# Values as weights in the sparse heads of a hybrid attention layer

**Profile.** One profiled execution on the slowest core, in us unless ns is written; L12 is line 12 of the kernel. 1 busy time (PEld: TensorE's weight loads), 2 busy tenths in 40 slices (PEclk: granted clock), 3 DMA queues, 4 the chain that ended last, 5 costly groups with the idle time before them and its releaser, 6 DMA issues.

```text
span 1786.1 us, 24094 instructions
## 1 busy us (share of the span) xinstructions
PE 1627.8 (91%) x9055; PEld 1354.4 (76%) x9055; DVE 744.1 (42%) x1751; ACT 547.9 (31%) x1134; POOL 402.2 (23%) x335
## 2 busy tenths in 40 slices
PE   5699999983889889998986999999999999999996
PEld 2587898982554655565644999999999999999995
DVE  0613999996445554555345022131230321312205
ACT  1735322212344454454446111211112212211112
POOL 0511111110111011011015423223122232322314
PEclk9999999995689899999877999999999999999998
DMA  8310466426223343242134211020111110211006
GB/s 261 95 42 25 121 215 206 142 75 190 80 78 85 107 120 107 80 118 66 44 105 127 71 48 47 25 69 23 47 47 47 47 47 23 59 35 47 0 1 118
DMA packets 148568, 146.95 MB, mean 82 GB/s; under 512 B 12125, under 2 KB 129182, under 8 KB 148490
## 3 DMA queue, kind: packets, MB, share of 16 engines
q1 hardware_dynamic: 147258, 141.46, 26.7%
q0 software_dynamic: 1232, 4.46, 1.4%
HBM read 126.60 MB, written 19.29 MB: 82 GB/s over the span
## 4 chain that ended last, share of the span: by engine, by line
PE 73%; DVE 16%; issue 3%; ACT 3%; DMA 2%; POOL 2%; SPq 1%; POOLq 0%; DVEq 0%; ACTq 0%
PE S L1900 29%; DVE scrap L1309 11%; PE T L1915 10%; PE PJ L1823 7%; PE PJ L1864 5%; PE PJ L1915 5%; PE PJ L1668 4%; PE S L1770 4%; PE T L1748 2%; DMA ada_more<-in_w_ada 1%; PE S L1687 1%; DVE sc L1478 1%; PE S L1777 1%; DVE ob L1462 1%; ACT aT L1099 1%
## 5 line engine op out<-in xcount | busy, mean ns | idle before, releaser
L1900 PE MATMUL S<-h2h,gh 128*128 128x352 f32 (+1 forms) x1056 | 346.7, 328 | 2.0 <-DVE top L1555 2.0
L1900 PE MATMUL S<-h2h,gl 128*128 128x352 f32 (+1 forms) x1056 | 346.1, 328 | 0.0
L1900 PE MATMUL S<-h2l,gh 128*128 128x352 f32 (+1 forms) x1056 | 345.9, 328 | 0.0
L1580 DVE TENSOR_TENSOR hv<-sg,S 128x352 f32<-128x352 f32 (+1 forms) x66 | 35.2, 533 | 496.4 <-ACT sg L1222 496.4
L1900 PEld LDWEIGHTS S<-h2h,gh 128*128 128x128 f32 x1056 | 198.9, 188 | 2.6 <-issue 2.2
L1900 PEld LDWEIGHTS S<-h2l,gh 128*128 128x128 f32 x1056 | 199.5, 189 | 0.4
L1900 PEld LDWEIGHTS S<-h2h,gl 128*128 128x128 f32 x1056 | 198.7, 188 | 0.0
L1309 DVE TENSOR_SCALAR_CACHE_REDUCE scrap<-work,cand 128x384 uint8<-128x384 f32 (+6 forms) x217 | 177.9, 884 | 1.1
L1478 DVE CUSTOM_DVE_ANT_0 sc<-S,ering 128x128 f32<-128x128 f32 (+8 forms) x144 | 104.3, 725 | 163.5 <-PE S L1777 97.3
L1668 PE MATMUL PJ<-hTh,wh 128*128 128x352 f32 (+3 forms) x504 | 168.1, 334 | 0.0
L1668 PE MATMUL PJ<-hTh,wl 128*128 128x352 f32 (+3 forms) x504 | 165.6, 329 | 0.0
(11 more groups left out here) (205 smaller groups left out, 2572.7 us busy)
## 6 DMA issues: line engine op xcount, KB each, us to landing
graw<-in_w_gu SPq DMA_DIRECT2D x44, 512.0 KB, 4.9
ada<-in_w_ada SPq DMA_DIRECT2D x20, 1024.0 KB, 7.5
draw<-in_w_down SPq DMA_DIRECT2D x22, 512.0 KB, 3.2
wraw<-in_w_in SPq DMA_DIRECT2D x20, 512.0 KB, 5.3
q_scratch<-qst SPq DMA_DIRECT2D x8, 544.0 KB, 2.9
xin<-in_x_p SPq DMA_DIRECT2D x8, 512.0 KB, 3.6
ada_more<-in_w_ada SPq DMA_DIRECT2D x4, 1024.0 KB, 12.0
xt<-in_x_p SPq DMA_DIRECT2D x8, 512.0 KB, 4.5
```

The lines of the kernel that those rows point to most:

```text
L1900: last = pe.matmul(S[u % 2][:, 512 * part:512 * part + n], wp[:, slot, k, 128 * part:128 * part + 128], hp[:, k, c0:c0 + n], start=(k == 0 ...
```

**Starting point.**

| what | value |
|---|---|
| time, median of 3 (lowest, highest) | 1786.33 us (1783.03, 1789.03) |
| the profiled execution's own time | 1787.95 us |
| its span in the profile | 1786.1 us |
| TensorE matmul busy over the span | 1627.8 us (91%) |
| VectorE / ScalarE / GpSimd busy | 42% / 31% / 23% |
| first and last product with the values (L1864) | 423.6 us, 927.9 us |
| TensorE / VectorE / ScalarE busy, 700 to 750 us | 44.24 / 27.96 / 24.12 us of 50 |

**Reference program.**

```python
def dsa_attn(q, k, v, qi, ki, wi, qpos, kpos, topk, tab):
    ...
    s = jnp.einsum('bqgnd,bqkgd->bqgnk', qg, kg)
    ...
    s = jnp.where(ok[:, :, None, None, :], s + bias, NEG_INF)
    p = jax.nn.softmax(s, axis=-1)
    o = jnp.einsum('bqgnk,bqkgd->bqgnd', p, vg)
    return o.reshape(B, Tq, DSA_WIDTH)
...
    o = jnp.concatenate([od, os_], axis=-1)
    return o.astype(h.dtype) @ w_out, new_rows
```

**Patch.** In the sparse steps the product is taken the other way round. The values (64 columns) are now the weights and the turned probabilities are the moving operand; the two maps write the lower and the upper 64 partitions of `PJ[0]`, alternating block by block. The output of a step so comes out with the head's width on the partitions, as `oT` wants it, and ScalarE copies it from `PJ[0]` to `oT`; the transpose of the head output, its bank in the rotation of `T` and VectorE's read of `PJ[0]` go for these steps. The division by the row sums is done before: VectorE scales the probabilities in `sc` in the slot after the exponentials, map by map, behind the bias of the newest step, and TensorE's transposes wait for that (`scaled`) instead of for the exponential.

```diff
--- before.py
+++ after.py
@@ -182,7 +182,7 @@
         T_ORDER += prob_groups(_s - 2)
     if tie_stage(_s, 1):
         T_ORDER += eq_groups(tie_stage(_s, 1))
-    if _s >= 3:
+    if _s >= 3 and not sparse(_s - 3):
         T_ORDER += [("o", _s - 3)]
 T_ORDER += [("f", t, half) for t in range(NT) for half in range(2)]
 T_INDEX = {k: i for i, k in enumerate(T_ORDER)}
@@ -394,6 +394,7 @@
         biased = sem("biased")
         exp_done = sem("exp_done")
         combined = sem("combined")
+        scaled = sem("scaled")
         pv_done = sem("pv_done")
         o_read = sem("o_read")
         o_squared = sem("o_squared")
@@ -559,6 +560,10 @@
 
             return sum(-(-nkeys(u) // 512) for u in TOPK_TILES if u < t) + min(q, (nkeys(t) - 1) // 512) + 1
 
+        def scaled_count(s, m):
+
+            return 8 * (s // 8) + 2 * (s % 8 - 4) + m + 1
+
         def diff_count(s):
 
             return 4 * (s // 8) + min(s % 8 + 1, 4)
@@ -1117,11 +1122,15 @@
             def head_out(s):
 
                 t, i, r, _ = step(s)
+                if sparse(s):
+
+                    act.wait_ge(pv_done, s + 1)
+                    act_copy(oT[:, t % 2, i, 0:r], PJ[0][:, 0:r]).then_inc(o_read, 1)
+                    return
                 bank = t_wait_full(act, ("o", s))
                 if i == 0 and t >= 2:
                     act.wait_ge(m_done, 2 * (t - 1))
-                gain = {} if sparse(s) else {"scale": subln[:, 0:1]}
-                act_copy(oT[:, t % 2, i, 0:r], bank[:, 0:r], **gain).then_inc(freed(("o", s)), 1)
+                act_copy(oT[:, t % 2, i, 0:r], bank[:, 0:r], scale=subln[:, 0:1]).then_inc(freed(("o", s)), 1)
 
             def out_out(t, half):
 
@@ -1487,29 +1496,31 @@
                         nc.vector.scalar_tensor_tensor(out=sc[0:r, s % 3, 0, 0:n], in0=sc[0:r, s % 3, 1, 0:n],
                                                        scalar=rlam[0:r, s % 4:s % 4 + 1], in1=sc[0:r, s % 3, 0, 0:n],
                                                        op0=ALU.mult, op1=ALU.subtract).then_inc(combined, 1)
-                if 2 <= slot < NSTEPS + 2:
+                    if 1 <= slot <= NSTEPS and sparse(slot - 1):
+
+                        s = slot - 1
+                        _, _, r, n = step(s)
+                        p = sc[0:r, s % 3, m, 0:n]
+                        nc.vector.tensor_scalar(p, p, rinv[0:r, s % 4, m:m + 1], None, ALU.mult
+                                                ).then_inc(scaled, 1)
+                if 2 <= slot < NSTEPS + 2 and not sparse(slot - 2):
 
                     s = slot - 2
                     t, i, r, _ = step(s)
                     dve.wait_ge(pv_done, s + 1)
-                    if s >= 2:
+                    if i >= 2:
                         t_wait_full(dve, ("o", s - 2))
-                    if sparse(s):
-                        for m in range(2):
-                            last = nc.vector.tensor_scalar(ob[0:r, s % 2, 64 * m:64 * m + 64],
-                                                           PJ[0][0:r, 64 * m:64 * m + 64],
-                                                           rinv[0:r, s % 4, m:m + 1], None, ALU.mult)
-                        last.then_inc(o_read, 1)
-                    else:
-                        nc.vector.tensor_scalar(ob[0:r, s % 2, :], PJ[0][0:r, 0:128], rinv[0:r, s % 4, 0:1], -1.0,
-                                                ALU.mult, ALU.mult).then_inc(o_read, 1)
-                        dve.wait_ge(o_read, s + 1)
-                        if diff_count(s) > 1:
-                            dve.wait_ge(o_squared, diff_count(s) - 1)
-                        nc.vector.tensor_tensor_reduce(out=obj[0:r, :], in0=ob[0:r, s % 2, :],
-                                                       in1=ob[0:r, s % 2, :], scale=1.0, scalar=0.0, op0=ALU.mult,
-                                                       op1=ALU.add, accum_out=oss[0:r, s % 2:s % 2 + 1]
-                                                       ).then_inc(o_squared, 1)
+                    elif t:
+                        t_wait_full(dve, ("o", s - 6))
+                    nc.vector.tensor_scalar(ob[0:r, s % 2, :], PJ[0][0:r, 0:128], rinv[0:r, s % 4, 0:1], -1.0,
+                                            ALU.mult, ALU.mult).then_inc(o_read, 1)
+                    dve.wait_ge(o_read, s + 1)
+                    if diff_count(s) > 1:
+                        dve.wait_ge(o_squared, diff_count(s) - 1)
+                    nc.vector.tensor_tensor_reduce(out=obj[0:r, :], in0=ob[0:r, s % 2, :],
+                                                   in1=ob[0:r, s % 2, :], scale=1.0, scalar=0.0, op0=ALU.mult,
+                                                   op1=ALU.add, accum_out=oss[0:r, s % 2:s % 2 + 1]
+                                                   ).then_inc(o_squared, 1)
                 t = tile_at(slot, 13)
                 if t is not None:
                     gated(t)
@@ -1740,7 +1751,7 @@
                 _, s, m, q = key
                 t, _, r, _ = step(s)
                 if sparse(s):
-                    pe.wait_ge(exp_done, 2 * s + m + 1)
+                    pe.wait_ge(scaled, scaled_count(s, m))
                 else:
                     pe.wait_ge(combined, diff_count(s))
                 bank = t_wait_free(pe, key)
@@ -1817,8 +1828,9 @@
                     pe.wait_ge(m_out, 2 * t + half)
                 if half == 0 and t + 1 in TOPK_TILES:
                     pe.wait_ge(rank_read, rank_count(t + 1, 1))
-                for i in range(8 * t, 8 * t + 8):
+                for i in range(8 * t, 8 * t + 4):
                     t_wait_freed(pe, ("o", i))
+                pe.wait_ge(o_read, 8 * t + 8)
                 for k in range(KB):
                     last = pe.matmul(PJ[1][0:r, :], oT[:, t % 2, k, 0:r], wout[:, k, 512 * half:512 * half + 512],
                                      start=(k == 0), stop=(k == KB - 1))
@@ -1833,14 +1845,11 @@
                     transpose_probs(key)
                 if tie_stage(slot, 1):
                     turn_equals(tie_stage(slot, 1))
-                if 3 <= slot < NSTEPS + 3:
+                if 3 <= slot < NSTEPS + 3 and not sparse(slot - 3):
 
                     s = slot - 3
                     r = rows_of(s // 8)
-                    if sparse(s):
-                        pe.wait_ge(o_read, s + 1)
-                    else:
-                        pe.wait_ge(o_ready, diff_count(s))
+                    pe.wait_ge(o_ready, diff_count(s))
                     bank = t_wait_free(pe, ("o", s))
                     pe.transpose(bank[:, 0:r], ob[0:r, s % 2, :], ident[0:r, 0:r]).then_inc(filled(("o", s)), 1)
                 if 2 <= slot < NSTEPS + 2:
@@ -1856,13 +1865,18 @@
                         pe.wait_ge(ld_v[t % 2], 32 * (t // 2 + 1))
                     elif i == 0:
                         pe.wait_ge(ld_vfix, 96)
-                    for m in range(2 if sparse(s) else 1):
-                        out = PJ[0][0:r, 64 * m:64 * m + 64] if sparse(s) else PJ[0][0:r, 0:128]
-                        c, e = (512 + 64 * ((i - 4) // 2), 64) if sparse(s) else (128 * i, 128)
-                        for j, (o, w) in enumerate(blocks):
-                            vt_ = j if t < 8 else 8 + j
-                            last = pe.matmul(out, aT[0:w, m, j, 0:r], vsb[0:w, vt_, c:c + e],
-                                             start=(j == 0), stop=(j == len(blocks) - 1))
+                    for j, (o, w) in enumerate(blocks):
+                        vt_ = j if t < 8 else 8 + j
+                        edge = dict(start=(j == 0), stop=(j == len(blocks) - 1))
+                        if sparse(s):
+
+                            c = 512 + 64 * ((i - 4) // 2)
+                            for m in range(2):
+                                last = pe.matmul(PJ[0][64 * m:64 * m + 64, 0:r], vsb[0:w, vt_, c:c + 64],
+                                                 aT[0:w, m, j, 0:r], **edge)
+                        else:
+                            last = pe.matmul(PJ[0][0:r, 0:128], aT[0:w, 0, j, 0:r],
+                                             vsb[0:w, vt_, 128 * i:128 * i + 128], **edge)
                     last.then_inc(pv_done, 1)
                 if out_half(slot):
                     out_projection(*out_half(slot))
```

**Effect.** The kernel now needs 4.5% more time.

The changed kernel takes 1866.74 us (median of 4, 1865.83 to 1867.62) against 1787.68 us of the kernel before (median of 4 runs): a ratio of 1.0452, 95% interval 1.0423 to 1.0482. It is slower by 79 us.

What follows compares the result with a forecast made beforehand. TensorE's nearly always busy attention stage was taken to set the pace. Some 32 slots at 1.6 us more, savings included, make 51 us; nine products give back 1 us each: net +42 us, 1828 us, range 1800 to 1866.

Steps and rivals of the forecast that it cites:

- 42 us of loss: Attention stage: 51 us from some 32 waiting slots, less 1 us each from nine products behind a differential head.
- some 50 us of work saved: TensorE, attention stage: 38 us from halved sparse values products and 12 us from 36 removed sparse head transposes.
- The next product waits for the copy, behind both exponentials: Attention slots: TensorE's next product waits for ScalarE's copy emptying its bank, beginning 3.9 us later in the slot shown.
- its 32 slots: Attention stage: some 32 waiting slots, four per tile, leaving out the last tile; together 51 us.
- The sparse products fall by half, as the two column halves overlap: Sparse values products on TensorE: 64-column weights in two column halves overlap, saving half of 76.7 us, 38 us.
- 1.6 us more per slot: Waiting attention slots: next scores start near 605.0 instead of 603.4, with both savings included.
- the slot that the forecast worked out: Attention slot with scores ending at 599.07 and copy at 603.05; product claimed to start 3.9 us later, taking 1.0 us.
- VectorE has room for the scalings: VectorE, sparse slots: two added scalings, bounded by the combine's 0.88 us for 640 keys, fit in its room.
- The rival that the halves don't overlap: Sparse values products: without overlap of column halves 38 us come on top, near 1866 us; no separate chance given.
- The rival that idle time swallows most of the wait: Attention slots: existing idle time and shorter products leave some 25 us of wait, giving 1761 us; chance of faster 0.09.

**Why the change made the kernel slower, and where the forecast of 1828 us fell short.**

The main cause is the place of one instruction in ScalarE's list. Before, VectorE emptied the product's bank soon after the product. After, ScalarE does it with a copy that stands behind both exponentials of the newest step, which need that step's scores and biases; so TensorE's next product waits for the whole chain from scores to exponentials. The trace after has 109 us of this wait in 35 places. With the copy alone moved to the head of the slot, and all else as changed, the kernel took 1747.09 us instead of 1866.74 us, 2.1% faster than before (ratio 0.9791, 0.976 to 0.9822). With a wait for the same exponentials alone added to the kernel before, it took 1923.94 us (one run) instead of 1785.17 us. The turned product is a gain; the place of the copy turns it into a loss.

The forecast was 42 us of loss: the new wait, less the idle time that it would swallow, less some 50 us of work saved. 79 us were measured. Point by point, as the forecast put it:

- **"The next product waits for the copy, behind both exponentials": right.** The direction, the wait and its 32 slots were as forecast; three short waits in the last tile came on top. One slot was priced at 3.9 us of wait, and it measured 4.13 us; but that slot is among the longer ones, and the mean of the 35 is 3.1 us.
- **"The sparse products fall by half, as the two column halves overlap": right.** At the full granted clock 16 instructions of 128 moving columns take 1.09 us on the two halves, where before 16 of 64 moving columns behind 128 columns of weights took 1.90 us (and 16 of 128 moving columns 1.95 us, so the weights set that pace). The new form takes 0.53 ns for a moving column, against 0.88 ns in the output projection with its 128 columns of weights; so the halves do overlap. The Trainium skill, "TensorEngine Tiling (Array Packing)", Performance Considerations, names this swap of the stationary and the streaming operand with two column tiles where the streaming operand has at most 64 columns; the trace agrees, with 1.09 against 1.90 us. With the copy moved ahead, TensorE's busy time over the whole kernel is 51 us below that of before (1576.9 against 1627.8 us), close to the 50 us that the forecast gave to products and transposes; part of the 51 us is a better clock (0.93 against 0.89 in the stage).
- **"1.6 us more per slot", the wait in it: two sizes wrong that cancelled.** The arithmetic took one slot for all 32: 3.9 us of wait in each, 125 us, where the trace has 109; and in each 1.3 us of idle time that was already there, ahead of transposes that waited for a copy to `oT`, swallowing part of it, some 40 us. The whole trace before has only 19.0 us of that idle time, and the trace after still has 19.1 us. So little was swallowed: TensorE's idle time grew by 100 us against 109 us of new wait. In its own terms the forecast had some 90 us more idle time (42 us, and the 50 us of work saved), so on this side it came out near by luck.
- **The clock was not in the sum: the step that failed.** The forecast priced the work behind the wait at its old pace, and so counted on 50 us less of it; TensorE's busy time fell by 21 us only. Where the granted clock fell to 0.50 in a wait, the work behind it ran at 1.2 GHz: the same 16 instructions took 1.98 us instead of 1.09, eight transposes 1.92 us instead of 1.09. In the slot that the forecast worked out, the product began about as long after the scores as forecast, but took 1.98 us instead of the 1.0 us assumed, and from scores to scores the slot took 9.3 us instead of 7.3 us. Against the kernel with the copy moved ahead, the changed kernel's busy time is 30 us longer with the same instructions, at a granted clock of 0.83 instead of 0.93 in the stage. Of the 37 us that the forecast lacks, some 10 are idle time and nearly 30 are this slower work.
- **"VectorE has room for the scalings": right.** Without the scaling the kernel took 1861.61 us, 5 us less than with it; the intervals of the two ratios overlap, so even that is not shown to be the scaling's.
- **The rival that the halves don't overlap, near 1866 us**, named nearly the measured time for the wrong reason: they do overlap. The rival that idle time swallows most of the wait, faster than before, fails by the 100 us of idle time.

So against the kernel with the copy moved ahead stand 90 us of idle time and 30 us of slower work, 120 us, less the 38 us that the turned product is worth by itself (1785.17 less 1747.09): 82 us by this sum, 79 us measured.

**What to carry to other kernels.**

When a change hands the emptying of a PSUM bank to another engine, look at what stands ahead of it in that engine's list in the same turn of the loop: the bank is free when that list comes to it, not when the data is there. Price the wait over all slots from the trace, and count idle time that may swallow it by its total in the trace, not by one slot. Then add the work behind the wait at the lower clock: with a wait alone added to the kernel before, TensorE's busy time grew by 69 us and its idle time by 67 us.

**What the runs showed of the hardware that was not expected.**

Waits of 2.5 us on average, 5.3 us at most, in 33 places (82.6 us in all) were enough to bring the mean granted clock of the attention stage from 0.89 (504 us) to 0.77 (635 us) when a wait alone was added to the kernel before, in a stage where TensorE still is busy for four fifths of the time (512.97 of 635.30 us). The fall can begin within the wait itself: around one wait of 3.47 us the clock was 1.00 in the 2 us ahead of it, 0.86 in the next 2 us, 0.50 after.

The length of a wait does not settle what it costs. Behind a wait of the same 2.72 us, the same product of 20 instructions took 1.31 us in the changed kernel, at a granted clock of 1.00, and 2.40 us in the kernel without the scaling, at 0.50. What made the difference no run shows.

```profile
693.94 1.31 PE L1875 MATMUL PJ<-aT,vsb 128*64 128x128 f32 x20 [2.72 <-ACT oT L1104]
```

```profile
693.67 2.40 PE L1868 MATMUL PJ<-aT,vsb 128*64 128x128 f32 x20 [2.72 <-ACT oT L1104]
```
